# The adaLN gate work of an output stage in smaller portions, its transfers on another queue

### What does this kernel compute?

```python
mod = c @ w_ada + b_ada                              # w_ada: 4096 x 12288
shift, scale, gate = jnp.split(mod, 3, axis=-1)
h = _rmsnorm(x, g_norm) * (1.0 + scale[:, None]) + shift[:, None]
proj = h @ w_in                                      # w_in: 4096 x 10240
# a gated convolution, an RG-LRU branch and an S5 branch work on proj
mixed = jnp.concatenate([out_a, out_b, out_c], axis=-1) @ w_out     # w_out: 4096 x 4096
x = x + gate[:, None] * mixed
y = _rmsnorm(x, g_final)
```

### What was edited?

TensorE's gate work is cut into smaller portions: `per` says how many ring slabs follow each of the 16 weight slabs, 0 after the first, 1 after the second, then 2 and 1 five times by turns, and 0 after the last four. TensorE waits for one ring slot at a time. The transposing matmuls come after slab 13 instead of 14, and ScalarE's copy and VectorE's addition move with them. The transfers of the gate ring go from GpSimd's queue to SyncE's, where each stands behind one load of `w_raw`; GpSimd keeps only the parts of x, and now paces them by the count of finished slabs.

```diff
--- before.py
+++ after.py
@@ -287,7 +287,6 @@
 
         block = ctx.enter_context(nc.Block())
         MIX_AT = (6, 8, 11, 13)
-        GATE_AT = (2, 6, 10, 13)
         FIN_DVE = 6
 
 
@@ -328,10 +327,18 @@
                     sp.wait_ge(w_lo_done, r * RING + n + 1 - RING)
                     sp.dma_start(RAW[:, n], a["w"][r * RING + n]).then_inc(w_landed[n], 16)
 
+            sp.wait_ge(bg_done, 4 + 1)
+            sp.wait_ge(lru_staged, 8 + 1)
+            sp.wait_ge(convb_staged, 4)
+            for n in range(RING):
+                sp.dma_start(ADA2[:, n], a["ada"][2 * ADA_J * SPG + n]).then_inc(gate_landed[n], 16)
             with sp.Fori(0, N_O * SPG // RING - 1) as r:
                 for n in range(RING):
                     sp.wait_ge(w_lo_done, SLAB_O + r * RING + n + 1)
                     sp.dma_start(RAW[:, n], a["w"][SLAB_O + (r + 1) * RING + n]).then_inc(w_landed[n], 16)
+                    sp.wait_ge(gate_used, r * RING + n + 1)
+                    sp.dma_start(ADA2[:, n], a["ada"][2 * ADA_J * SPG + (r + 1) * RING + n]).then_inc(
+                        gate_landed[n], 16)
 
             for half in range(2):
                 sp.wait_ge(fin_dve, half + 1)
@@ -477,23 +484,23 @@
 
 
             pe.wait_ge(c_back, 16)
+            per = [0, 1] + [2, 1] * 5 + [0] * 4
             with pe.Fori(0, N_O) as j:
+                n = 0
                 for c in range(SPG):
                     if c % 2 == 0:
                         pe.wait_ge(mix_lo_done, c // 2 + 1)
                     slab(SLAB_O + j * SPG, c, KT, Q_O + j, H_HI, H_LO, T)
-                    if c in GATE_AT:
-                        turn = GATE_AT.index(c)
-                        for n in range(RING):
-                            pe.wait_ge(gate_landed[n], 64 * j + 16 * (turn + 1))
-                        for n in range(RING):
-                            for kk in range(2):
-                                k = 2 * (RING * turn + n) + kk
-                                r = 32 * (k % 4)
-                                last = mm(A0[0][r:r + 32, :], CT[:, k, :], ADA2[:, n, kk, :], start=k < 4,
-                                          stop=k >= KT - 4)
-                            last.then_inc(gate_used, 1)
-                    if c == 14:
+                    for _ in range(per[c]):
+                        pe.wait_ge(gate_landed[n % RING], 64 * j + 16 * (n // RING + 1))
+                        for kk in range(2):
+                            k = 2 * n + kk
+                            r = 32 * (k % 4)
+                            last = mm(A0[0][r:r + 32, :], CT[:, k, :], ADA2[:, n % RING, kk, :], start=k < 4,
+                                      stop=k >= KT - 4)
+                        last.then_inc(gate_used, 1)
+                        n += 1
+                    if c == 13:
                         pe.wait_ge(gacc_out, j + 1)
                         pe.wait_ge(gmod_done, j + 1)
                         for b in range(BLK):
@@ -781,10 +788,9 @@
 
             def group_o(j, last_group):
                 nb = SLAB_O + j * SPG
-                for c in range(AHEAD, SPG + (1 if last_group else AHEAD)):
-                    if c < SPG or not last_group:
-                        hi(nb, c)
-                    if c == 16:
+                for c in range(AHEAD, SPG if last_group else AHEAD + SPG):
+                    hi(nb, c)
+                    if c == 15:
                         act.wait_ge(gate_used, 16 * (j + 1))
                         fn(ACC2[:], A0[0][:], ACT.Copy).then_inc(gacc_out, 1)
                 for b in range(BLK):
@@ -1146,7 +1152,7 @@
                 for c in range(AHEAD, SPG + (2 if last_group else AHEAD)):
                     if c < SPG or not last_group:
                         lo(SLAB_O + j * SPG, c)
-                    if c == 17:
+                    if c == 16:
                         dve.wait_ge(gsel_done, j + 1)
                         tt(MOD[:, 2], A0[1][:, 0:36].rearrange("p (b n) -> p b n", n=9),
                            bias9(C_BADA + 64 + 4 * j), ADD).then_inc(gmod_done, 1)
@@ -1297,22 +1303,11 @@
                 wait(out_b, 32 * (i + 1))
 
 
-            wait(bg_done, 4 + 1)
-            wait(lru_staged, 8 + 1)
-            wait(convb_staged, 4)
-            for n in range(RING):
-                pool.dma_start(ADA2[:, n], a["ada"][2 * ADA_J * SPG + n]).then_inc(gate_landed[n], 16)
             wait(mix_lo_done, 8)
-            for k in range(N_O * SPG // RING - 1):
-                for n in range(RING):
-                    wait(gate_used, RING * k + n + 1)
-                    pool.dma_start(ADA2[:, n], a["ada"][2 * ADA_J * SPG + RING * (k + 1) + n]).then_inc(
-                        gate_landed[n], 16)
-                if k % 2 == 1 and k < 16:
-                    g = k // 2
-                    if g:
-                        wait(x_back, 16 * g)
-                    pool.dma_start(X[:, 4 * g:4 * g + 4, :], a["x"][:, 4 * g:4 * g + 4, :]).then_inc(x_back, 16)
+            for g in range(8):
+                wait(slab_done, SLAB_O + 6 + 10 * g + 1)
+                pool.dma_start(X[:, 4 * g:4 * g + 4, :], a["x"][:, 4 * g:4 * g + 4, :]).then_inc(x_back, 16)
+                wait(x_back, 16 * (g + 1))
             wait(rstd2_done, 1)
             for k in range(4 * FIN_DVE, KT):
                 tt(X[:, k, :], X[:, k, :], RST2[:], MUL).then_inc(fin_pool, 1)
```

### What does the profiler show before the change?

The page is one execution under the profiler, slowest core; times in us unless marked ns, Lnnn a source line. Parts: engine busy times, 40 slices in busy tenths (PEclk is TensorE's granted clock), DMA queues, the critical chain, the costliest instruction groups (busy, mean ns, idle before and its releaser), DMA issues.

```text
span 2128.2 us, 36471 instructions
## 1 busy us (share of the span) xinstructions
PE 1996.5 (94%) x13066; PEld 1727.2 (81%) x13066; DVE 1050.4 (49%) x1324; ACT 799.4 (38%) x1075; POOL 501.0 (24%) x629
## 2 busy tenths in 40 slices
PE   2887999999999998999989999999999999999994
PEld 0111777778999997989979899999988899899893
DVE  4812233334447677676777455555653333333344
ACT  3001223233234444444435545647563233332232
POOL 0000000000107765867667101000011111111111
PEclk9999999999999999999999999999999999999997
DMA  8999999998543433334433544354557877767763
GB/s 314 410 409 383 338 342 347 343 330 290 179 139 128 141 116 129 129 112 140 133 118 124 169 147 163 128 183 134 170 197 263 301 273 279 261 247 276 256 227 138
DMA packets 129150, 473.89 MB, mean 223 GB/s; under 512 B 14640, under 2 KB 15472, under 8 KB 128960
## 3 DMA queue, kind: packets, MB, share of 16 engines
q1 hardware_dynamic: 103824, 378.58, 50.0%
q0 software_dynamic: 23248, 85.22, 10.9%
q10 hardware_dynamic: 2016, 9.42, 1.1%
HBM read 463.09 MB, written 10.07 MB: 222 GB/s over the span
## 4 chain that ended last, share of the span: by engine, by line
PE 73%; POOL 7%; DMA 7%; DVE 5%; issue 5%; ACT 1%; ACTq 1%; POOLq 0%; SPq 0%; DVEq 0%
PE m L368 22%; PE m L370 21%; PE m L369 21%; DMA ada_ring<-in_ada 6%; PE aux L386 4%; PE aux L493 3%; POOL s_tmpp L1254 1%; POOL s_tmpp L1251 1%; DVE w_lo L827 1%; PE aux L474 1%; DVE x L1178 1%; POOL cos L1212 1%; POOL s_h__105 L1250 1%; POOL sin L1210 1%; DMA ada_ring_x<-in_ada 1%
## 5 line engine op out<-in xcount | busy, mean ns | idle before, releaser
L368 PE MATMUL m<-h_hi,w_hi 128*128 128x320 f32 x3584 | 1128.5, 315 | 4.8 <-DVE w_lo L827 4.6
L370 PE MATMUL m<-h_hi,w_lo 128*128 128x320 f32 x3584 | 1109.2, 309 | 0.0
L369 PE MATMUL m<-h_lo,w_hi 128*128 128x320 f32 x3584 | 1109.1, 309 | 0.0
L827 DVE TENSOR_TENSOR w_lo<-w_raw,w_hi 128x1024 fp32r<-128x1024 f32 x456 | 576.4, 1278 | 827.0 <-ACT w_hi L522 826.3
L522 ACT ACTIVATE w_hi<-w_raw 128x1024 fp32r<-128x1024 f32 x456 | 477.9, 1056 | 860.8 <-PE m L370 696.1
L368 PEld LDWEIGHTS m<-h_hi,w_hi 128*128 128x128 f32 x3584 | 674.7, 188 | 104.9 <-issue 95.1
L369 PEld LDWEIGHTS m<-h_lo,w_hi 128*128 128x128 f32 x3584 | 675.3, 188 | 0.8
L370 PEld LDWEIGHTS m<-h_hi,w_lo 128*128 128x128 f32 x3584 | 674.8, 188 | 0.0
L1309 POOL DMA_DIRECT2D gate_ring<-in_ada x124 | 64.8, 529 | 433.2 <-PE aux L493 430.9
L386 PE MATMUL aux<-ada_ring,c_T 128*32 128x512 f32 x512 | 123.4, 621 | 25.0 <-DMA ada_ring<-in_ada 25.0
L386 PEld LDWEIGHTS aux<-ada_ring,c_T 128*32 128x32 f32 x512 | 17.5, 109 | 124.6 <-DMA ada_ring<-in_ada 121.7
(11 more groups left out here) (239 smaller groups left out, 1512.2 us busy)
## 6 DMA issues: line engine op xcount, KB each, us to landing
w_raw<-in_w SPq DMA_DIRECT2D x456, 512.0 KB, 3.8
ada_ring<-in_ada SPq DMA_DIRECT2D x128, 512.0 KB, 9.0
ada_ring_x<-in_ada SPq DMA_DIRECT2D x128, 512.0 KB, 6.0
gate_ring<-in_ada POOLq DMA_DIRECT2D x128, 512.0 KB, 6.3
x<-in_x ACTq DMA_DIRECT2D x1, 5120.0 KB, 16.5
x<-in_x POOLq DMA_DIRECT2D x8, 640.0 KB, 8.9
out_y<-x SPq DMA_DIRECT2D x7, 640.0 KB, 2.9
part_b<-part_b POOLq DMA_DIRECT2D x4, 688.0 KB, 6.2
```

Source lines behind the costliest of these rows:

```text
L368: mm(out, w_hi, hi[:, k, :], start=k == k0, stop=False)
L369: mm(out, w_hi, lo[:, k, :], start=False, stop=False)
L370: last = mm(out, w_lo, hi[:, k, :], start=False, stop=k == k0 + nk - 1)
L827: tt(W_LO[:, c % RING], RAW[:, c % RING].rearrange("p (k n) -> p k n", k=2), W_HI[:, c % RING].bitcast(F32), SUB).then_inc(w_lo_done, 1)
```

### How fast was the old version?

| | |
|---|---|
| median of 3 runs | 2130.27 us (2130.18 to 2130.29) |
| the profiled execution | 2130.27 us, its span 2128.2 us |
| TensorE matmul busy | 1996.5 us (94%) |
| VectorE / ScalarE / GpSimd busy | 1050.4 / 799.4 / 501.0 us |
| mean granted clock of TensorE | 0.983 |
| moved from HBM | 463.09 MB |

### Faster or slower?

The edit cost 1.6% of the run time.

The changed kernel takes 2162.7 us (median of 4 runs, 2161.74 to 2164.5) against 2130.22 (4 runs, 2128.98 to 2130.29): ratio 1.0155, 95% interval 1.0141 to 1.0169, so 1.55% slower. The forecast was 2166.5, the range 2158 to 2172.

A forecast was written before the change was run, and what follows sets the result against it. TensorE was taken to bound the output stage. Gate work of +36.7 us and -0.5 at the start, with nothing for the queue and the rest, gave +36.2 on 2130.27, so 2166.5 us, range 2158 to 2172.

The forecast's parts named there:

- The price of a visit: TensorE's output stage: gate bursts of two matmuls cost 1.17 us, of four 1.19, of eight 2.05; in all +36.7 us.
- a neighbouring row: Single ring slabs in the first stage: four instructions (2 matmuls) busy for 1.05 us, the nearest case to a burst of two.
- The period: Sign in the output stage: a group's period rises from 65.4 by 4.8 to 70.2 us.
- The start: Start of the output stage: earlier ring issue gains 2.1 us, half clock loses 1.7; taken as -0.5, bounds -3.7 and +3.0.
- SyncE's queue: Ring loads between weight loads on one in-order queue: both still land in time, so nothing counted.
- Rival C: SyncE's queue starves TensorE in the output stage: late ring slabs and clock drops add 24 us, 2190; chance 6%.
- The drain: Tiling-mode changes drain TensorE: fixed 0.33 us a visit; 11 visits instead of 4 alone would add an estimated 18 us.

The follow-up runs named there:

- pairs: The changed kernel with 8 visits of two ring slabs a group, six of them behind consecutive slabs, instead of 11 visits; 2145.97 us, ratio 1.0079.
- the bursts later: The kernel before with its gate bursts after slabs 4, 7, 10 and 13 instead of 2, 6, 10 and 13; 2127.31 us, ratio 0.9983.
- the fastest: The kernel before with bursts after slabs 4, 7, 10, 13 and the fourth output slab's split ahead of the last four activation splits; 2125.72 us, ratio 0.9975.

### Why was the prediction right?

*The price of a visit.* Predicted 1.17 and 1.19 us, measured 1.17 and 1.19. The value for two matmuls was a guess from a neighbouring row, with ends of 0.51 and 1.19. It held since a set with empty columns takes as long as a full one, which the runs with 6 for 8 and with 1 for 2 matmuls show directly. The period, 70.2, came out to the tenth.

*The start.* This is the term that was mis-sized. The step was "I take a gain of 2.1 - 1.7 = 0.4, rounded to -0.5". The landing took 3.2 us instead of 4.6: the DMA engines were nearly idle when it was issued, while 4.6 is a median of loads in a busy stage. So the pause was 1.7 us and not 3.2. The 3.4 us of half clock behind it came as forecast, but by luck: the forecast took them from a pause of 2.94 us, and pauses of 1.6 and 1.8 at the same place had none. Measured from the end of the product the gain is 17.29 - 15.25 = 2.04 us. With it the sum is 36.7 - 2.04 = 34.66, and 34.9 is measured in the profile. The medians differ by 32.5. Without the half clock the start would gain some 1.65 more (15.25 - 13.60), and the sum would be 33.0. That is near the medians, but no run shows what the clock did in the timed executions.

*SyncE's queue.* I counted nothing, and in the changed kernel TensorE waits for nothing there. But the argument did not go deep enough: "the load falls, if anything" holds for portions of one and two by turns. Six visits of two slabs in a row (pairs) already cost 8.8 us more than summed, some 7 of them inside the groups, with late ring slabs in the chain, and bursts of four slabs cost 26 with the same queue. Rival C was a real mechanism that the new portions kept away. The landing times show it: 4.6 before, 5.5 in the changed kernel, 7.5 with the queue alone.

*Sum of parts.* Queue alone +26, portions alone +37.6, both +34.9 (all from the product on). The parts don't add, as each sets what the other costs. What the queue gives beside the small portions is 2.7 us at the start, by the earlier issue and the shorter half clock.

*The drain.* The Trainium skill, "TensorEngine Tiling (Array Packing)", Key Properties, has a drain at each change of the tiling mode. The fixed part of 0.33 us that the pitches give agrees with it, though no run tells a drain from another fixed cost of a visit. Taken alone, with matmuls in proportion, that part makes an estimated 18 us of the loss; the other half comes from the six visits a group that run two of four streams empty.

### What carries over to other kernels?

Where narrow matmuls fill only a part of the array's columns, count visits and sets of four, not matmuls: a visit with one costs what a visit with four costs. Small portions space the transfers out (on the same queue weights landed after 5.5 us instead of 7.5), but they pay the switch and the empty columns each time, on the engine that sets the end. When transfers are put behind others on one in-order queue, look at how many are released at once, and at what else the engine behind them has to do: here the late weights held up ScalarE's copy of the sums.

### What did the runs show of the hardware?

- A single 32-column float32 matmul over 512 columns, between full-width ones, holds TensorE for 0.97 us, two for 0.98, four for 1.00, and eight for 1.85; six for eight take 1.85 as well. By the pitch of the slabs, a visit of one to four costs 1.17 to 1.19 us and one of eight 2.05.
- Pauses of TensorE at the start of this stage, and the half clock that began in them or shortly behind them: 6.8 us of it with pauses of 3.1 us (the portions alone) and 4.7 (before, and six for eight); 3.4 us with 3.6 (the queue alone), 2.4 (the bursts later) and 1.7 (the changed kernel); none with 1.8 (one visit more), 1.6 (one matmul for two) and 1.5 (the fastest). The length of the pause alone does not tell.
- A load of 512 KB lands 3.2 us after its issue when the DMA engines were idle before it. The median of the weight loads is 4.6 us in the stage before the change, and 7.5 where up to eight loads leave together.
